# Mixed tokens of the values: four pairs ahead of the first value chunk instead of two

## The edit

The number of pairs mixed ahead of the first value chunk goes from 2 to 4: pairs 0 and 1 at the group's mark, pairs 2 and 3 one step behind it. The other four are mixed inside the first two value chunks, where before six were mixed inside the first three. Pair e + 4 is mixed where pair e is used; its high part stands in ScalarE's order at that value chunk, its low part in VectorE's at the step behind it, ahead of that step's weight split. The two PSUM banks and the four AX buffers stay as they are.

```diff
+AHEAD = 4
...
-            at = MARKS["mixed", g]
             for e in range(KT // MK):
-                if e < 2:
+                if e < AHEAD:
+                    at = MARKS["mixed", g] + (e // 2)
                     pe[at].append(("mixed_tokens", (g, e)))
-                at = VALUE_AT[g, (e - 2) * MK // QK] if e >= 2 else MARKS["mixed", g]
-                act[at].append(("mixed_high", (g, e)))
-                dve[at].append(("mixed_low", (g, e)))
+                    act[at].append(("mixed_high", (g, e)))
+                    dve[at].append(("mixed_low", (g, e)))
+                else:
+                    at = VALUE_AT[g, (e - AHEAD) * MK // QK]
+                    act[at].append(("mixed_high", (g, e)))
+                    dve[at + 1].append(("mixed_low", (g, e)))
...
-    return what == "mixed_low" and arg[1] >= 2 or what == "keep_block" and BWO <= arg < BUP
+    return what == "mixed_low" and arg[1] >= AHEAD or what == "keep_block" and BWO <= arg < BUP
...
             def mixed_tokens(g, e):
-                if e < 2:
+                if e == 0:
                     pe.wait_ge(S("scores_kept"), g + 1)
...
-                else:
+                if e >= 2:
                     pe.wait_ge(S("mixed_low"), mix_number(g, e) - 1)
...
                 for e in range(q * QK // MK, (q + 1) * QK // MK):
                     pe.wait_ge(S("mixed_low"), mix_number(g, e) + 1)
-                    if e + 2 < KT // MK:
-                        mixed_tokens(g, e + 2)
+                    if e + AHEAD < KT // MK:
+                        mixed_tokens(g, e + AHEAD)
```

## What the kernel has to compute

```python
h = rmsnorm(x, p['norm_mix_g'])
z = h @ p['w_in']
o_gla, s_gla_new = chunked_gated_linear_attention(gla_q, gla_k, gla_v, gla_log_a, s_gla)
...
# inside, for every token t:
#   S_t = diag(exp(log_a_t)) S_{t-1} + k_t v_t^T ;  o_t = S_t^T q_t
```

## The kernel as it stood

| | |
|---|---|
| time, median of 3 (lowest to highest) | 1459.98 us (1458.63 to 1464.27) |
| span of the profiled execution, slowest core | 1466.0 us (all cores 1435.5 to 1466.0) |
| TensorE busy | 1303.9 us, 89% |
| VectorE busy | 1052.6 us, 72% |
| ScalarE busy | 804.7 us, 55% |
| chain that ended last | TensorE 56%, VectorE 17%, DMA 15%, ScalarE 7% |
| mixing matmuls (L817) | 384, busy 56.0 us, from 312 to 728 us |
| mean granted TensorE clock, slowest core | 0.903 |

### One profiled run, no edit

One profiled execution on the slowest core, in us unless ns is written; L12 is line 12 of the kernel. 1 busy time (PEld: TensorE's weight loads), 2 busy tenths in 40 slices (PEclk: granted clock), 3 DMA queues, 4 the chain that ended last, 5 costly groups with the idle time before them and its releaser, 6 DMA issues.

```text
span 1466.0 us, 16975 instructions; the slowest of 8 cores (1435.5 to 1466.0 us)
## 1 busy us (share of the span) xinstructions
PE 1303.9 (89%) x6894; PEld 973.5 (66%) x6894; DVE 1052.6 (72%) x1119; ACT 804.7 (55%) x806; POOL 20.4 (1%) x39
## 2 busy tenths in 40 slices
PE   3799999989999999989999999989778898887766
PEld 1576777776787788878999777657445454455433
DVE  4757687767667778868657666555678988887777
ACT  3645454655636457576533555544546565656665
POOL 0000000000000000000000000100000000000000
PEclk8899999998767799989989999988779989987999
DMA  9766666768756768695654986896899999999994
GB/s 280 268 209 227 243 236 230 243 213 283 222 187 230 251 206 274 223 314 196 215 189 173 324 287 255 285 326 205 304 331 341 342 333 344 335 324 334 346 344 206
DMA packets 56997, 391.44 MB, mean 267 GB/s; under 512 B 6940, under 2 KB 7936, under 8 KB 12048
## 3 DMA queue, kind: packets, MB, share of 16 engines
q1 hardware_dynamic: 53192, 373.90, 75.0%
q0 software_dynamic: 3728, 16.45, 3.5%
HBM read 385.46 MB, written 4.87 MB: 266 GB/s over the span
## 4 chain that ended last, share of the span: by engine, by line
PE 56%; DVE 17%; DMA 15%; ACT 7%; issue 4%; SPq 1%; DVEq 0%; ACTq 0%
DMA raw<-in_w_rest 13%; DVE wL L1391 10%; PE B L743 7%; PE B L740 7%; PE B L760 6%; PE B L761 6%; PE B L764 5%; ACT wH L1081 4%; PE B L788 3%; PE B L789 3%; PE B L798 3%; DMA raw<-in_w_heads 2%; PE B L876 2%; PE B L817 2%; PE B L839 1%
## 5 line engine op out<-in xcount | busy, mean ns | idle before, releaser
L1391 DVE TENSOR_TENSOR wL<-raw,wH 128x2048 fp32r<-128x2048 f32 (+1 forms) x344 | 776.0, 2277 | 230.5 <-ACT wH L1081 230.0
L1081 ACT ACTIVATE wH<-raw 128x2048 fp32r<-128x2048 f32 (+1 forms) x344 | 647.4, 1899 | 213.8 <-DMA raw<-in_w_rest 79.9
L740 PE MATMUL B<-wH,XA 128*84 128x512 f32 (+1 forms) x724 | 221.1, 431 | 33.7 <-ACT wH L1081 21.1
L743 PE MATMUL B<-wL,XA 128*84 128x512 f32 (+1 forms) x724 | 218.9, 428 | 23.6 <-DVE wL L1391 23.2
L743 PEld LDWEIGHTS B<-wL,XA 128*84 128x84 f32 x724 | 118.6, 168 | 99.7 <-DVE wL L1391 41.2
L740 PEld LDWEIGHTS B<-wH,XA 128*84 128x84 f32 x724 | 113.4, 167 | 93.3 <-ACT wH L1081 26.0
L760 PE MATMUL B<-hH,wH 128*128 128x264 f32 x384 | 102.9, 302 | 2.2 <-issue 2.2
L761 PE MATMUL B<-hL,wH 128*128 128x264 f32 x384 | 101.4, 299 | 0.0
L876 PEld LDWEIGHTS B<-stack,Z 84*128 84x128 f32 x444 | 65.4, 217 | 33.5 <-ACT Z L1081 15.2
L760 PEld LDWEIGHTS B<-hH,wH 128*128 128x128 f32 x384 | 78.7, 205 | 5.1 <-issue 4.1
L876 PE MATMUL B<-stack,Z 84*128 84x42 f32 x444 | 64.5, 301 | 18.9 <-ACT Z L1081 10.0
(11 more groups left out here) (269 smaller groups left out, 1609.0 us busy)
## 6 DMA issues: line engine op xcount, KB each, us to landing
raw<-in_w_rest SPq DMA_DIRECT2D x187, 1024.0 KB, 17.5
raw<-in_w_heads SPq DMA_DIRECT2D x160, 1024.0 KB, 7.1
raw<-in_w_rest SPq DMA_DIRECT2D x8, 768.0 KB, 22.8
xa<-in_xa SPq DMA_DIRECT2D x1, 2112.0 KB, 17.3
gtok<-in_xtok POOLq DMA_DIRECT2D x1, 2048.0 KB, 12.6
s0g<-in_s_gla POOLq DMA_DIRECT2D x4, 512.0 KB, 6.0
out_gla_s<-s0g POOLq DMA_DIRECT2D x4, 512.0 KB, 3.1
mem<-in_mem POOLq DMA_DIRECT2D x1, 2048.0 KB, 16.9
```

The lines of the kernel that those rows point to most:

```text
L740: pe.matmul(dst, X[:, q * QK + k, :], wh[:, k, :], start=(q == 0 and k == 0), stop=False)
L743: mm = pe.matmul(dst, X[:, q * QK + k, :], wl[:, k, :], start=False, stop=(st["last"] and k == QK - 1))
L1081: return act.activation(dst, src, ACT.Copy, scale=scale)
L1391: return dve.tensor_tensor(dst, x, y, op)
```

## Forecast, written ahead of the run

TensorE was taken to bound about 300 to 745 us, VectorE and ScalarE close behind. Removing 19.0 us, adding about 5 and 7 us, and giving about 4 us to the clock left 3 us: 1457 us, range 1447 to 1468 us.

## Measured

The kernel now needs 2.0% more time.

The changed kernel took 1495.53 us (median of 4, 1492.63 to 1496.37), the kernel before 1462.12 us beside it. The ratio is 1.0199, 95% interval 1.0158 to 1.0241: slower by 1.6 to 2.4%, outside the range of 1447 to 1468 us. Each ratio is to the kernel before timed beside that run.

A forecast was written before the change was run, and what follows sets the result against it.

The forecast's parts named there:

- All 19.0 us of waits for low parts come off: TensorE, about 300 to 745 us: waits ending with a low part, 15.6 us before mixing and 3.4 us before value matmuls, vanish.
- about 12 us of new waits come on: TensorE in the value chunks: new waits of about 5 us at the first chunk and about 7 us at the second.
- the sum: Path from about 300 to 745 us: 19.0 us removed, about 5 and 7 us new, leaving 7 us before the clock.
- A new wait of 1.5 us at the first value chunk in groups 2, 3 and 7: Two PSUM banks make the fifth pair wait for the third's low part: about 1.5 us each, about 5 us in all.
- One to two us of waiting for each HGRN group at the seventh pair: Second value chunk: the seventh pair waits for the fifth's low part, 1 to 2 us per HGRN group, about 7 us total.
- It ends slower, at 1470 us, if the low part comes behind one more split: VectorE usually late behind one more 2.28 us weight split, one delay in each of six groups: about 1470 us.
- The clock takes about 4 us of the gain back: TensorE's clock was 0.78 with some idle time, 0.68 fully busy; less idle lowers it, giving back about 4 us.

## Review

### Why the prediction was wrong

The main cause of the measured 2.0% is a wait for a copy. The change lets TensorE stand still early in a group's value stretch and run through its end without any mixing, faster than ScalarE gets its weight chunks. ScalarE's copy of the values stood behind the split of a chunk that had not landed, and TensorE waited for the copy before the output matmuls, 10.9 us a core where it was 2.5 us, with a longer stretch at half clock behind: 13.7 us where it was 6.8 us behind the outputs of group 2 on core 5. With that copy alone moved ahead of the split, the changed kernel's ratio fell from 1.0199 (1.0158 to 1.0241) to 1.0036 (0.9988 to 1.0083), while the same move took the kernel before only to 0.9957 (0.9936 to 0.9979). That is about 1.2 of the 2.0 points, with an estimated 0.7 points either way; on the cores that the lower clock level of 0.81 did not touch, the move gave back 15.5 of the 19.0 us by which group 7's values ended later.

- *All 19.0 us of waits for low parts come off, 15.6 us before the mixing and 3.4 us before the value matmuls, and about 12 us of new waits come on.* As a bound the 19.0 us stand, but little of them was removed. The 3.4 us before the value matmuls went; the wait before the mixing went from 13.8 to 16.6 us, mean of the cores. With pairs 2 and 3 mixed ahead and pairs 4 to 7 left in their old places it even grew to 23.6 us: the wait ends when VectorE gets there, and TensorE coming sooner only begins it sooner. The prediction took waits off the sum that were set by the other engine's order.
- *A new wait of 1.5 us at the first value chunk in groups 2, 3 and 7, about 5 us in all.* It is there, but mostly smaller: on core 5 none in group 2, 0.21 us in group 3 and 0.56 us in group 7. Only core 1 has the full size once, 1.52 us in group 3.
- *One to two us of waiting for each HGRN group at the seventh pair.* The place was right, the size was not: 4.77 to 5.52 us in groups 4 to 6 on core 5, group 4 being a GLA group, 1.73 us in group 3, another one, and nothing in group 7. The prediction counted only the low part's own work of 1.35 us and left out what stood ahead of it in VectorE's order: the next group's scan of 2.50 us and a weight split of 2.28 us. The Trainium skill, "TensorE: Matmul & The Clock Gate", section "Architectural detail: the array is 16× 32×32, not 1× 128×128", says that ScalarE and VectorE work strictly in the order of their queues. By that rule a high or low part can't pass the work ahead of it. The trace agrees: on core 5 of the changed kernel VectorE's low part at 555.34 us came behind the scan at 550.30 and the split at 553.13 us, and ScalarE's copy at 343.39 us behind the split at 341.58 us.
- *It ends slower, at 1470 us, if the low part comes behind one more split.* The mechanism was there: the wait in group 5 grew by 2.21 us where the split takes 2.28 us, and the kernel before with that order alone was slower by 1.2% (0.2 to 2.2%). But with the low parts put back ahead of the split the changed kernel was still slower by 1.4% (1.0 to 1.8%), so this was not the larger part.
- *The wait for the values was not in the sum at all.* This is the step that failed most: the prediction stopped at the matmuls it reordered, and did not ask what the next consumer, the output matmuls, would wait for once the value chunks ended sooner after their mixing. Where the sum had nothing, the copy cost over 8 us more idle time a core, and clock on top.
- *The clock takes about 4 us of the gain back.* This rested on two stretches of core 5, one with idle time at a mean clock of 0.78 and a fully busy one at 0.68: less idle time, lower clock. The first mixes tokens and the second does not, and core 5 stood at the 0.81 level for 30.6 of the 34 us and 21.9 of the 39 us. On core 0, which never stood there, the same two windows have 0.83 and 0.87, the other way round. In the changed kernel idle time and half clock grew together: 69.8 to 93.1 us at 0.50 a core up to the end of group 7's values, worth 12.3 us with all levels counted, more than the 7.9 us of added idle time. The Trainium skill, "TensorE: Matmul & The Clock Gate", section "HAM oscillation — how this bites in real kernels", says that waiting lowers the clock and the work behind the wait then starts slow. The trace agrees in part: the clock of core 5 also fell to 0.50 at the output matmuls of group 2 where no wait stood before them, for 6.8 us, and behind the 3.06 us wait it stayed there for 13.7 us.

Left open is how the last 0.8% divides between the low parts behind the split and the two value chunks that now carry all the mixing. It was not separated: putting the low parts back ahead of the split in the changed kernel, and putting them behind it in the kernel before, gave ratios whose intervals are 0.8 and 2 points wide.

### What to carry to other kernels

A wait shown before an instruction is set by what its releaser's engine does ahead of it; sum that engine's order up to the releaser, in both orders, before taking the wait off. When work is moved out of the end of a stretch, look at the first consumer behind the stretch, and at any copy that stands in an engine's order behind an instruction that can wait for a DMA: put the short copy that a busy engine needs ahead of it.

### What the runs showed of the hardware that was not expected

What a wait on TensorE cost in clock depended on where it stood. This compares cores that never stood at 0.81, from 300 us to the end of group 7's values, with the kernel before. With pairs 2 and 3 ahead and nothing else, the waits in front of the mixing grew: 11 us more idle time a core, and only 2.4 us more lost to the clock. In the changed kernel the waits in front of the small output matmuls grew: 9 us more idle time, and 11.5 us more lost to the clock. With the copy moved it was 4 us more idle time and 2.5 us more lost to the clock. These are single profiled runs, and why the place matters is not shown.

The level of 0.81 comes to two cores at a time: in the stretch from 300 us to the end of group 7's values, cores 4 and 5 of the kernel before spent 128 and 125 us there, cores 2 and 3 of the changed kernel 144 and 137 us, and the other cores none. In the profiled runs with the copy moved no core stood there in this stretch. The Trainium skill, "TensorE: Matmul & The Clock Gate", section "Seeing it yourself", names a limit of 13/16 for a whole die whose cores run dense matmuls. 13/16 is 0.8125, and the trace agrees with that level but not with the whole die: two of its four cores had it and the other two did not. Why one profiled run has it and another does not is not shown here.
